# Last unit: the first 144 positions of the row list take the normalised rows from SBUF instead of PSUM

**Trace summary.** The page is one execution under the profiler, slowest core; times in us unless marked ns, Lnnn a source line. Parts: engine busy times, 40 slices in busy tenths (PEclk is TensorE's granted clock), DMA queues, the critical chain, the costliest instruction groups (busy, mean ns, idle before and its releaser), DMA issues. The chain is left out here.

```text
span 1671.9 us, 18074 instructions
## 1 busy us (share of the span) xinstructions
PE 1317.4 (79%) x5530; PEld 755.9 (45%) x5530; DVE 1346.6 (81%) x3359; ACT 402.6 (24%) x976; POOL 1119.4 (67%) x1043
## 2 busy tenths in 40 slices
PE   7997987889698498787997589887977937666567
PEld 6667633455375263345574264444445412222122
DVE  7859999987588997996768899997758888677663
ACT  5432223234112121324220221333111212001010
POOL 1005776777766666787767756778777777777773
PEclk9999898999799699898999879999989969988889
DMA  9389999999999999999999999999999999999997
GB/s 272 108 267 362 408 404 407 409 398 363 406 404 399 409 404 405 374 389 363 377 406 409 404 406 403 409 392 382 359 407 409 409 410 409 410 409 410 409 409 311
DMA packets 202147, 639.62 MB, mean 383 GB/s; under 512 B 22666, under 2 KB 39940, under 8 KB 202052
## 3 DMA queue, kind: packets, MB, share of 16 engines
q0 software_dynamic: 147728, 537.72, 82.0%
q1 hardware_dynamic: 49628, 99.92, 16.3%
q10 hardware_dynamic: 4696, 0.83, 0.3%
HBM read 637.35 MB, written 1.05 MB: 382 GB/s over the span
## 5 line engine op out<-in xcount | busy, mean ns | idle before, releaser
L694 POOL DMA_INDIRECT arena<-in_peer_u_dram,expert x512 | 559.0, 1092 | 310.0 <-issue 143.0
L694 POOL DMA_INDIRECT arena<-in_peer_v_dram,expert x512 | 552.7, 1080 | 201.0 <-issue 138.2
L2804 PE MATMUL bank<-arena,diag 128*128 128x512 f32 x768 | 433.0, 647 | 217.6 <-DMA arena<-in_peer_v_dram,expert 151.1
L2075 DVE SCALAR_TENSOR_TENSOR arena<-arena,normed 128x1024 f32<-128x1024 f32 x331 | 396.5, 1224 | 59.3 <-DMA arena<-in_peer_u_dram,expert 54.5
L2807 PE MATMUL bank<-arena,diag 128*128 128x512 f32 x768 | 415.3, 624 | 0.0
L2804 PEld LDWEIGHTS bank<-arena,diag 128*128 128x128 f32 x768 | 136.7, 202 | 412.3 <-issue 353.2
L2073 DVE SCALAR_TENSOR_TENSOR arena<-arena,bank 128x1024 f32<-128x1024 f32 x181 | 215.6, 1219 | 84.1 <-DMA arena<-in_peer_u_dram,expert 82.8
L2807 PEld LDWEIGHTS bank<-arena,diag 128*128 128x128 f32 x768 | 154.3, 201 | 200.0 <-issue 200.0
L1190 ACT ACTIVATE diag<-ident,weight 128x128 f32<-128x128 f32 x384 | 131.0, 392 | 227.8 <-DVE weight L2092 122.1
L2086 DVE SCALAR_TENSOR_TENSOR x<-arena,weight,x 128x1024 f32<-128x1024 f32 x96 | 123.4, 1285 | 22.9 <-DMA arena<-in_peer_v_dram,expert 21.4
L2156 PEld LDWEIGHTS bank<-h_cm,wring 128*128 128x128 f32 x768 | 94.3, 201 | 11.9 <-issue 7.2
(11 more groups left out here) (502 smaller groups left out, 1527.9 us busy)
## 6 DMA issues: line engine op xcount, KB each, us to landing
wring<-in_w_in_dram SPq DMA_DIRECT2D x40, 1024.0 KB, 11.6
wring<-in_peer_w_q_dram SPq DMA_DIRECT2D x25, 1024.0 KB, 11.9
wring<-in_w_out_dram SPq DMA_DIRECT2D x16, 1024.0 KB, 9.4
arena<-in_peer_u_dram,expert POOLq DMA_INDIRECT x512, 13.8
arena<-in_peer_v_dram,expert POOLq DMA_INDIRECT x512, 15.4
arena<-in_peer_w_q_dram SPq DMA_DIRECT2D x7, 1024.0 KB, 11.8
wring<-in_w_in_dram SPq DMA_DIRECT2D x4, 512.0 KB, 11.4
x<-in_x_dram SPq DMA_DIRECT2D x2, 512.0 KB, 7.3
```

The source lines that it names most:

```text
L694: nc.gpsimd.indirect_dma_start(out=rows[g % RING], out_offset=None, in_=tables[kind], in_offset=bass.IndirectOffsetOnAxis(ap=expert[:, n % ...
L2075: ins = stt(row, row, 1.0, hb, ALU.mult, ALU.mult, accum_out=dots[:, slot:slot + 1])
L2804: half = mm(bank[6][:, :], d, row[:, 0:512], start=first, stop=end)
```

**Starting point.**

- time, median of 3 (range): 1669.77 us (1668.42 to 1671.84)
- profiled execution, its time and its span: 1673.69 us, span 1671.9 us
- busy share of the span: PE, DVE, ACT, POOL: 79%, 81%, 24%, 67%
- data moved: 639.62 MB, mean 383 GB/s
- last unit, 1337 to 1672 us: median time from issue to landing of a v row, of a u row: 17.0 us, 16.7 us
- 1000 to 1320 us (dot products from SBUF for most of it): the same: 13.0 us, 12.5 us
- same stretch: mean of a gather on POOL, v rows, u rows: 1108 ns, 1199 ns
- waits of POOL from 1330 us on, by what ended them: issue 63.3 us in 207 pieces; VectorE's dot products 10.6 us; PE 4.2 us; VectorE's v rows 3.6 us
- last gather issued, last row landed, end: about 1647, 1661, 1672 us

**Computes.**

```python
# D_MODEL 1024, SEQ 256, DEPTH 2, PEER_HEADS 8, PEER_TOPK 16, tables u_tab, v_tab: 16384 x 1024 f32
def peer_ffn(h, w_q, sub_keys, u_tab, v_tab):
    def block_fn(hb):                                   # 128 tokens: one "unit" of the kernel
        ...                                             # expert: 8 x 16 row numbers per token; gate: softmax
        u_sel = jnp.take(u_tab, expert, axis=0)
        act = gelu(jnp.einsum('thkd,td->thk', u_sel, hb))
        v_sel = jnp.take(v_tab, expert, axis=0)
        return jnp.einsum('thk,thkd->td', gate * act, v_sel)
for l in range(DEPTH):
    x = x + mixed @ w_out[l]
    x = x + peer_ffn(rms_norm(x, norm_ffn[l]), ...)
```

**Change tried.** In the last unit (n = 3) the dot products at positions below 144 of `ORDER` read the second operand from `normed` in SBUF; those from 144 on read the PSUM copy. The wait for the copy moves from position 0 to position 144. The copy itself is still made at the same place. The other units are as before: `PSUM_DOTS` is still read for them, and unit 3's entry is no longer needed.

```diff
+LAST_IN_SBUF = 144
...
-        PSUM_DOTS = (LEAD, ROWS_BY[1]["turned"], ROWS_BY[2]["turned"], ROWS)
+        PSUM_DOTS = (LEAD, ROWS_BY[1]["turned"], ROWS_BY[2]["turned"])
...
         def dot_in_psum(n, q):
 
-            return q < PSUM_DOTS[n]
+            return q >= LAST_IN_SBUF if n == UNITS - 1 else q < PSUM_DOTS[n]
...
                         if kind == 0 and dot_in_psum(n, q):
-                            if q == 0:
+                            if q == (LAST_IN_SBUF if n == UNITS - 1 else 0):
                                 dve.wait_ge(hb_ok, 2 * n + 2)
                             ins = stt(row2, row2, 1.0, hb_psum[n], ALU.mult, ALU.mult, accum_out=dots[:, slot:slot + 1])
```

**Effect.** New time over old: 1.0097, so slower.

The changed kernel takes 1685.35 us (median of 10 runs, 1680.2 to 1694.78) against 1669.83 us before: ratio 1.0097, 95% interval 1.0074 to 1.012, about 16 us slower. The profiled execution has a span of 1685.1 us.

The account below looks back on a forecast made before the run. The prediction took the last unit to be bound by its transfers. Of 25 us of missing gathers, the lead absorbs about 14 and ring waits a few, leaving about 8 us of idle DMA time: 1678 us, between 1668.5 and 1690.

Parts of the forecast that it names:

- The unit is bound by transfers at 1.28 us a gather, and GpSimd is just ahead at 1.25: Last unit: DMA engines full at 408 to 409 GB/s, 1.28 us per 512 KB gather; GpSimd needs 0.95 plus 0.30 us.
- VectorE's own time doesn't change, and the cost is on GpSimd: Last unit: a product takes 1.22 us from PSUM, 1.21 from SBUF; what the change adds is on GpSimd.
- one delayed gather of unit 2: Unit 2: a gather started 0.06 us into a product from SBUF took 1.96 us, the next, outside one, 0.93.
- Some 20 gathers, 25 us, go missing: Last unit, 1338 to about 1520 us: 10 gathers in place of 16 in 20 us, then 114 in place of 128.
- ring waits: Last unit: GpSimd's waits, 18 us in the whole unit, expected to absorb a few us of the 25 us missing.
- The lead of 17 us absorbs about 14: Last unit: GpSimd's lead, about 17 us from issue to landing, takes up about 14 of the 25 us missing.
- the floor: Last unit: the part of the 17 us from issue to landing not counted in the about 14 us absorbed.
- The products from SBUF end at about 1520 us: Last unit: the products reading SBUF were expected to run from 1338 to about 1520 us.
- Nothing is won back later: Last unit from row 144 on: the DMA engines are the limit again, so their idle 8 us stay lost.
- The other side, that the lead covers everything: Last unit: GpSimd grows under 0.1 us a gather, time stays 1669.5 us; within 0.2% was given 0.21.

**Why the prediction was right on the side and short on the size.**

The main cause: in the kernel after, 82 products on VectorE read both inputs from SBUF, and a gather that GpSimd starts while such a product runs ends only 0.81 us after the product does. Gathers of the last unit grew from 0.94 to 1.06 us on average, 17 fewer were started from 1338 to 1520 us, GpSimd's lead over the transfers ran out, and the DMA engines, which set the end, moved 366 instead of 409 GB/s until the products read PSUM again. The kernel went from 1669.83 to 1685.35 us. That it is GpSimd's lateness and not a slowing of the transfers by the reads of SBUF is shown from both sides: with every product from PSUM and a clear of a 128x256 tile put before each of 142 gathers the transfers fell to 360 to 369 GB/s in the same way, and with SBUF only at positions 48 to 143 they ran at 409 GB/s from 1400 to 1440 us, while 16 products in a row read SBUF.

1. *The unit is bound by transfers at 1.28 us a gather, and GpSimd is just ahead at 1.25.* Right. When GpSimd was made to clear a 128x64 tile before each of 142 gathers, these came every 1.27 us and the time stayed (ratio 0.9994, 0.9979 to 1.001); with a 128x256 tile they came every 1.435 us and the kernel took 0.74% more (0.49 to 0.99%), with every product from PSUM as before. The limit between the two is where the prediction put it.

2. *VectorE's own time doesn't change, and the cost is on GpSimd.* Right: 1226 against 1221 ns a product, and 26 us more of busy GpSimd. The prediction took the mechanism from one delayed gather of unit 2. The trace after bears it out: the delay is what is left of the product less 0.13 us, and nothing for a gather that starts before the product. With PSUM, 81 gathers started inside products from 1338 to 1535 us, and none took over 0.95 us. The Trainium skill, SBUF — State Buffer, "Who interferes with whom", says that a VectorE instruction with two SBUF inputs contends with a GpSimd instruction that reads SBUF, and that one with at most one SBUF input, outside the modes that use both port pairs, does not. The trace agrees, if the reading that it blocks is that of the row numbers, which lie in SBUF; no run here shows which part of the gather waits. The same section of the Trainium skill infers that `tensor_tensor` leaves the making of descriptors alone. For the fused form used here, with both inputs in SBUF, that would be wrong: gathers went from 0.94 to as much as 1.99 us.

3. *Some 20 gathers, 25 us, go missing, 3 us of which are ring waits that are no longer there.* Right within a little. Net of the ring waits (time in which GpSimd waits for a free row buffer) 17 were missing from 1338 to 1520 us (141 started before, 124 after), 22 us, as forecast. In the first 22 us 12 started in place of 17; in the next 160 us the gather was 1.11 us long, where 1.10 was forecast.

4. *The lead of 17 us absorbs about 14.* This is the step that failed: the term was too large. 17 us is the median landing time of the whole unit; in its first 22 us, where the loss begins, it was 14.2 us. And a gather has a landing time even when next to nothing is queued ahead of it: in the starved stretch after the change, 1360 to 1540 us, it was 6.0 us. So the lead could give some 8 us there (10.5 at most, taken from 16.5 us, the median before from 1360 to 1540 us). The prediction allowed about 3 us for the floor and had no row for it.

5. *The products from SBUF end at about 1520 us.* They ended at 1532 us, since the unit itself had become slower, and the transfers were at 343 GB/s from 1520 to 1540 us, 3 us more. The sum can be redone by the start of two gathers of the list, the same in both kernels. Gather 12 (counted from 0) started at 1337.91 us before and 1333.65 after, gather 152 at 1517.78 before and 1539.48 after: GpSimd fell 26 us behind net of the ring waits, where the prediction had 22. The changed kernel was 4.3 us ahead at the first of them and ended 13.2 us later, so the cost was 17.5 us, and 8.5 us were absorbed, by the lead and by what the end gives back (6). So of the error about 5 us are the lead's and 4 us the longer delay. This is an account of one execution of each; the medians put the cost at 15.5 us (12 to 20 us by the interval), and the forecast was 8 us.

6. *Nothing is won back later.* Right as to the rate: the transfers were at 408 to 409 GB/s before and at 409 after from 1540 us until the list runs out, and the limit there is the same in both kernels. Only in the last 31.9 us does the profiled execution after move more than that before (320 against 280 GB/s, 3.1 us), which the prediction didn't have; the 17.5 us above are net of it.

7. *The other side, that the lead covers everything.* It did so for a part of the change: with SBUF only at positions 48 to 143 the kernel was within 0.08% of before (-0.06 to 0.22%), and with SBUF only at positions 0 to 47 it was 0.17% slower (0.03 to 0.3%). Together they would be 0.25%; the change costs 0.97%. So there is no price per product. There is a store of 8 to 10.5 us, and what goes beyond it is paid. With all 128 products from SBUF the kernel was 1.45% slower (1.16 to 1.73%).

What was not run: a product with two SBUF inputs whose result goes to PSUM. All products here write to SBUF before and after, so the inputs are what the change differs in, but whether the writing has a part in the hold is open.

**What to carry to other kernels.**

Where GpSimd issues the transfers that bound a kernel, a copy of one operand in PSUM can be worth more than it looks on VectorE: the product was as fast from SBUF, and the kernel 1% slower. Compare the interval between gathers with that of the transfers, and the landing time with that of an empty queue: the first tells whether the lead shrinks, the difference of the landing times, taken where the delay begins, how much there is to lose. A lead that absorbs each of two small costs doesn't absorb their sum.

**What the runs showed of the hardware that was not expected.**

- The hold can also go the other way. A gather started at 1358.18 us, 0.03 us after a product, took 0.94 us, and the product 1.29 in place of 1.22; another at 1355.90 us, 0.04 us after a product, took 1.98, and the product 1.22. While products ran back to back from 1338 to 1360 us, 8 of the 12 gathers took 1.97 to 1.99 us.
- The hold finds its own phase. With all products from SBUF the transfers were at 367 GB/s from 1360 to 1600 us and at 410 from 1600 to 1640 us, with the same two instructions at work.
- The 0.30 us of issue between two gathers can hide other work of GpSimd: a clear of 0.17 us moved the next gather by 0.03 us, one of 0.33 us by 0.19.
- The share of the DMA engines' busy time hardly shows a starved queue: 0.97 against 1.03, where the rate fell by 11%. The rate and the landing time show it.
